# First tile of a hybrid encoder layer: two weight roundings and three FFN down loads issued at other places

## The chip, the cores and the metric

The kernel runs on all 8 NeuronCores of one Trainium2 chip, each with its own half of a sequence: 4 batches of 8192 frames make 8 pieces of 4096 frames. The same program runs on every core. The metric is the device time of the slowest core, in microseconds.

A core has five engines with queues of their own: TensorE (PE, matrix products), VectorE (DVE), ScalarE (ACT), GpSimd (POOL) and SyncE (SP). Here SyncE only issues DMAs, and GpSimd issues DMAs and computes small reciprocal square roots. The engines wait for each other by semaphores.

## The reference

One layer, then a last norm. Cut to what matters:

```
h = rms_norm(x, norm1_g);  proj = h @ w_in              # -> u_A | v_A | x_B | gate_A | gate_B
y_a = gmlp_mixer(u_A, v_A, ...)                         # 128-frame blocks, masked spatial mix
y_b = s5_mixer(x_B, ...)                                # state space scan, then a GLU
merged = sigmoid(gate_A) * (y_a @ w_branch_a) + sigmoid(gate_B) * (y_b @ w_branch_b)
x = x + merged @ w_out
h2 = rms_norm(x, norm2_g)
x = x + (silu(h2 @ w_ffn_gate) * (h2 @ w_ffn_up)) @ w_ffn_down   # 1024 -> 2816 -> 1024
out = rms_norm(x, norm_f_g)
```

x is (4, 8192, 1024) in float32. The weights are float32 too; the kernel rounds them to bfloat16 and multiplies in bfloat16.

## The kernel before

**Tiles.** A core works on its 4096 frames in 8 tiles of 512 (`tt` = 0 to 7). Ahead of them stands a part that runs the state space over the preceding 4096 frames, so that the own tiles start from the right state. A tile has these stages on TensorE: the input projections (`f_half`), the spatial mix, the two branch products with the merge (`mA`, `mB`), the output product (`wo`), and between its pieces the next tile's x_B and v projections; then the FFN: gate and up for f = 0 to 21 (L1079, L1086), in which small products of the next tile's state space stand, and down (L1103) in two halves `h` of 22 steps with 4 matmuls each.

**Weights.** A weight is cut into chunks of 128 x 4096 values (1024 KB in bfloat16; a few are smaller): `("g", fc)` and `("u", fc)` for fc = 0 to 5 are the gate and up weights of four f each (two in fc = 5), `("d", h, i)` for h = 0, 1 and i = 0, 1, 2 are the down weights. The text calls them g0 to g5, u0 to u5, and d00 to d12. All chunks pass through one ring of 5 slots (`ring`, `NRING`), in the order in which TensorE reads them: load number n uses the slot of load n - 5. `refill` (L497) waits until the last reader of load n - 5 is done and, if that one was rounded here, until its store has landed. Around the change the order of loads is: wo0, wo1, wB, v0, v1 (the last three for the next tile), g0, u0, g1, u1, g2, u2, g3, u3, g4, u4, g5, u5, d00, d01, d02, d10, d11, d12.

So g1 takes the slot of wB, u1 that of v0, g2 that of v1, u2 that of g0, u3 that of g1, u4 that of g2, g5 that of u2, u5 that of g3, d00 that of u3, d01 that of g4, d02 that of u4, d10 that of g5, d11 that of u5.

**First tile and later tiles.** The weights lie in DRAM as float32 (`w_f`). In the first tile GpSimd's `cast` (L764) issues a DMA that reads float32 and writes bfloat16 into the ring slot, and SyncE's `keep` (L634) waits until it has landed and stores the slot to `w_d`. Each store counts up the chunk's semaphore `C[s]`. Later tiles, and the down chunks of all tiles, come from `w_d` by SyncE's `load` (L624), which in tiles 0 and 1 waits for `C[s]`. The six down chunks are rounded from DRAM to DRAM by `convert` (L735), four of them long before, d11 and d12 behind the last cast.

**What sets the order.** It is written out by hand: each engine runs its program in the order of the code, and an instruction that waits holds up all behind it on its engine. On GpSimd (`pool_program`, L808 to L831) the first tile's casts stand between the norms; `v_rstd` (L759) waits for VectorE's sums of the next tile's v, which need the v products. On SyncE (`sp_program`, L704 to L717) the stores and loads of the FFN stand one behind another, and after d11 comes `chunks_back` (L594), a store to `y_d`, a wait for its landing, and a load back.

Of the kernel before, what the change touches and what calls it, by code (L numbers as in the profile page):

```python
# [73 lines left out]
def build_program():  # L74
# [113 lines left out]
    def XT_own(tt):  # L188
        return homes(tt)[1].get([4, 512], BF16)
# [307 lines left out]
    def refill(engine, key):  # L497


        n = load_no[key]  # L500
        if n >= NRING:
            s_free, v_free = used_by[n - NRING]
            engine.wait_ge(s_free, v_free)
            last = key_of[n - NRING]
            if converted(last):
                engine.wait_ge(C[weight(last)], 16)
# [9 lines left out]
    def slot(key):  # L516
        return ring[:, load_no[key] % NRING, :]
# [30 lines left out]
    def sp_program(sync):  # L548
# [75 lines left out]
        def load(tt, *what):  # L624

            key = (what[0], tt) + what[1:]
            s = SLOT_NO[what]
            refill(sync, key)
            if tt < 2:
                sync.wait_ge(C[s], 16)  # L630
            size = SLOTS[s][1]
            sync.dma_start(out=slot(key)[:, 0:size], in_=w_d[s, :, 0:size]).then_inc(landed[key][0], 16)
# [38 lines left out]
        for tt in range(NTILES):  # L671
            if tt:
                for h in range(6):
                    load(tt, "f", h)
                for b in range(4):
                    store(tt - 1, b)
            if tt < LAST:
                for b in range(4):
                    load_x(tt + 1, b)
            take = load if tt else (lambda _, *what: keep(*what))  # L680
            for half in range(2):
                take(tt, "mA", half)
                take(tt, "mB", half)
            if tt < LAST:
                sync.wait_ge(E_f, 24 * tt + 24)
                for b in range(4):
                    s, v = rows_ready(n_norm1(tt + 1, b))
                    sync.wait_ge(s, v)
                    sync.dma_start_transpose(out=hTa[:, :, b * 128:(b + 1) * 128], in_=hb[:, b, :]).then_inc(L_hT[b], 16)
            if tt:  # L690
                if tt < LAST:
                    load(tt + 1, "wB")
                take(tt, "wo", 0)
            else:
                take(tt, "wo", 0)
                load(tt + 1, "wB")
            take(tt, "wo", 1)
            if tt < LAST:
                for h in range(2):
                    load(tt + 1, "v", h)  # L700
            if tt == 0:
                chunks_out(sync, NTILES + 1, XT_own(1))
                chunks_in(NTILES + 1, U_own(1))
            for fc in range(6):  # L704
                take(tt, "g", fc)
                if fc == 1 and 0 < tt < LAST:
                    chunks_in(NTILES + tt + 1, U_own(tt + 1))
                take(tt, "u", fc)
                if fc == 0 and 0 < tt < LAST:
                    chunks_out(sync, NTILES + tt + 1, XT_own(tt + 1))  # L710
            for h in range(2):
                for i in range(3):
                    if (h, i) == (1, 2) and tt < LAST:
                        chunks_back(tt + 1)
                    load(tt, "d", h, i)
            if tt < LAST:
                load(tt + 1, "glu")  # L717
        for b in range(4):
# [5 lines left out]
    def pool_program(g):  # L724
# [34 lines left out]
        def v_rstd(tt, b):  # L759
            i = 4 * tt + b  # L760
            g.wait_ge(V_vs, 3 * i + 3)
            rsqrt(rs_v[:, b:b + 1], ms_v[:, b:b + 1]).then_inc(P_v, 1)

        def cast(*keys):  # L764

            for what in keys:
                key = (what[0], 0) + what[1:]
                s = SLOT_NO[what]
                refill(g, key)
                size = SLOTS[s][1]  # L770
                g.dma_start(out=slot(key)[:, 0:size], in_=w_f[s, :, 0:size]).then_inc(landed[key][0], 16)
# [36 lines left out]
        for tt in range(NTILES + 1):  # L808
            if tt:
                for b in range(4):  # L810
                    g.wait_ge(A_fsq, 4 * (tt - 1) + b + 1)
                    if tt >= 2:
                        g.wait_ge(V_out, 4 * (tt - 2) + b + 1)
                    rsqrt(rs_f[:, b:b + 1], ms_f[:, b:b + 1]).then_inc(P_f, 1)
            if tt == NTILES:
                break
            if tt < LAST:
                for b in range(4):
                    norm(n_norm1(tt + 1, b))
            if tt == 0:  # L820
                cast(("wo", 1))
            for b in range(4):
                norm(n_norm2(tt, b))
            if tt == 0:
                cast(("g", 0), ("u", 0))
            if tt < LAST:
                for b in range(4):
                    v_rstd(tt + 1, b)
            if tt == 0:
                cast(*[(k, fc) for fc in range(1, 6) for k in "gu"])  # L830
                convert(("d", 1, 1), ("d", 1, 2))  # L831


# [1107 lines left out]
```

## Time and profile before

| | |
|---|---|
| three runs, slowest core | 2122.09, 2124.55, 2126.22 us; median 2124.55 |
| the profiled execution | 2124.5 us |
| its spans | core 5: 2122.5 us (the slowest, profiled below); others 2105.3 to 2116.7 |
| mean granted TensorE clock | 0.960 (core 5) to 0.968 (core 0) |
| TensorE busy | 1938.2 us, 91% of the span |
| VectorE, ScalarE, GpSimd busy | 53%, 30%, 12% |
| DMA | 383.88 MB, mean 181 GB/s |
| chain that ended last | TensorE 77%, VectorE 8%, DMA 8%, issue 4% |

TensorE's share is high everywhere except in the first part of the run. The chain names DMA with 8%, and half of that is the line `DMA arena<-w_f`, the casts out of the float32 weights. How to read the rows further below: a time at the start of a row is counted from the first instruction of the span; L12 is line 12 of the kernel; `arena` is the whole of SBUF, `ps` PSUM; `w_f`, `w_d`, `y_d`, `xt_d` are DRAM tensors. In brackets at a row's end stands how long the engine was idle before it, and what ended that. "x8" is the number of instructions merged into a row.

### The profile page before, as it was taken

What the parts mean: (1) busy time and instruction counts of PE and PEld (TensorE: products, weight loads), DVE (VectorE), ACT (ScalarE), POOL (GpSimd) and SP (SyncE); (2) the same over time, 40 slices, a digit from 0 to 9 for tenths busy, and PEclk for the clock granted to TensorE, in tenths of its full rate; (3) what the DMA queues carried; (4) which work ended last, traced back from release to release, by engine and by line L of the source; (5) the groups of instructions that cost most, each with busy time, mean ns of one, the idle gap of its engine ahead of it and who ended that gap; (6) DMA issues with size and microseconds to landing.
All of it is one profiled execution on the core that took longest, in us unless ns stands there. A gap on an engine that the chain in (4) does not pass through costs nothing.

```text
span 2122.5 us, 33381 instructions; the slowest of 8 cores (2105.3 to 2122.5 us)
## 1 busy us (share of the span) xinstructions
PE 1938.2 (91%) x10756; PEld 925.0 (44%) x10756; DVE 1126.7 (53%) x2064; ACT 642.6 (30%) x1103; POOL 248.9 (12%) x389
## 2 busy tenths in 40 slices
PE   2697676967999999999999999999999999999897
PEld 1363332433444444444444444444444444444443
DVE  7876884344174825573556446552657173825312
ACT  6663221411234214321433232413242234213210
POOL 6661001100011001000110001000010011000001
PEclk9788897988999999999999999999999999999999
DMA  8969669699564356635664465545744565364332
GB/s 249 208 162 229 160 144 209 187 198 224 208 236 164 134 191 206 215 114 188 218 198 149 159 225 164 177 149 192 235 142 151 193 227 181 104 215 162 136 133 96
DMA packets 123222, 383.88 MB, mean 181 GB/s; under 512 B 42672, under 2 KB 67632, under 8 KB 91696
## 3 DMA queue, kind: packets, MB, share of 16 engines
q1 hardware_dynamic: 108656, 343.47, 48.3%
q0 software_dynamic: 5040, 33.56, 10.5%
q10 hardware_dynamic: 9360, 4.72, 0.9%
q8 instruction: 94, 1.54, 0.3%
q14 instruction: 72, 0.59, 0.1%
HBM read 351.57 MB, written 62.13 MB: 195 GB/s over the span
## 4 chain that ended last, share of the span: by engine, by line
PE 77%; DVE 8%; DMA 8%; issue 4%; ACT 2%; POOL 1%; DVEq 0%; SPq 0%; POOLq 0%; ACTq 0%
PE ps L939 14%; PE ps L1103 14%; PE ps L1086 12%; PE ps L1079 12%; PE ps L1059 5%; PE ps L1039 5%; DMA arena<-w_f 4%; PE ps L868 3%; PE ps L876 3%; PE ps L1046 2%; DVE arena L1380 2%; DMA arena<-norm_g 1%; PE ps L929 1%; DMA xt_d<-arena 1%; DMA arena<-w_d 1%
## 5 line engine op out<-in xcount | busy, mean ns | idle before, releaser
L1086 PE MATMUL ps<-arena 128*128 128x512 bf16 x1408 | 337.9, 383 | 18.3 <-DMA arena<-w_f 18.3
L939 PE MATMUL ps<-arena 128*128 128x512 bf16 x1536 | 344.3, 383 | 8.6 <-DVE arena L1613 8.2
L1079 PE MATMUL ps<-arena 128*128 128x512 bf16 x1408 | 337.3, 383 | 7.8 <-DMA arena<-w_f 6.4
L1103 PE MATMUL ps<-arena 128*128 128x512 bf16 x1408 | 306.7, 380 | 6.6 <-DMA arena<-w_d 6.6
L747 POOL TENSOR_TENSOR arena<-arena 128x1 f32<-128x1 f32 x160 | 51.9, 325 | 1654.5 <-ACT arena L1123 1462.9
L1123 ACT ACTIVATE arena<-arena 128x1024 bf16<-128x1024 f32 x160 | 168.8, 1055 | 215.9 <-DVE arena L1750 132.0
L1354 ACT ACTIVATE arena<-ps 128x512 f32<-128x512 f32 x176 | 104.4, 597 | 426.3 <-PE ps L1079 395.8
L939 PEld LDWEIGHTS ps<-arena 128*128 128x128 bf16 x1536 | 149.6, 99 | 188.5 <-issue 19.8
L1086 PEld LDWEIGHTS ps<-arena 128*128 128x128 bf16 x1408 | 138.6, 99 | 189.5 <-issue 27.0
L1813 DVE TENSOR_TENSOR arena<-arena,ps 128x512 bf16<-128x512 f32 x176 | 119.7, 686 | 184.3 <-PE ps L1086 182.0
L1103 PEld LDWEIGHTS ps<-arena 128*128 128x128 bf16 x1408 | 137.7, 98 | 172.3 <-issue 8.7
L1079 PEld LDWEIGHTS ps<-arena 128*128 128x128 bf16 x1408 | 135.4, 99 | 166.1 <-issue 14.4
L1822 DVE TENSOR_TENSOR arena<-arena,ps 128x512 f32<-128x512 f32 x64 | 39.7, 682 | 285.3 <-PE ps L1103 285.3
L876 PE MATMUL ps<-arena 128*128 128x512 bf16 x512 | 129.1, 406 | 5.4 <-ACT arena L1152 5.4
L1039 PE MATMUL ps<-arena 128*128 128x512 bf16 x512 | 123.1, 384 | 3.3 <-DVE arena L1679 3.3
L1059 PE MATMUL ps<-arena 128*128 128x512 bf16 x512 | 116.6, 386 | 5.2 <-DMA arena<-w_f 4.5
L1221 ACT ACTIVATE arena<-ps 128x512 bf16<-128x512 f32 x128 | 76.2, 595 | 148.9 <-PE ps L939 148.9
L868 PE MATMUL ps<-arena 128*128 128x512 bf16 x512 | 116.8, 384 | 0.0
L749 POOL TENSOR_TENSOR arena<-arena 128x1 f32<-128x1 f32 x160 | 103.3, 646 | 23.8 <-POOL arena L747 1.5
L1687 DVE SCALAR_TENSOR_TENSOR arena<-arena 128x1024 bf16<-128x1024 f32 x64 | 81.4, 1280 | 40.4 <-POOL arena L749 38.3
L853 PE MATMUL ps<-arena 128*128 128x128 bf16 x544 | 46.3, 235 | 61.7 <-POOL arena L783 36.9
L1744 DVE SCALAR_TENSOR_TENSOR arena<-arena 128x1024 f32<-128x1024 f32 x32 | 41.1, 1285 | 98.1 <-POOL arena L749 98.1
(148 smaller groups left out, 2028.5 us busy)
## 6 DMA issues: line engine op xcount, KB each, us to landing
arena<-w_d SPq DMA_DIRECT2D x193, 1024.0 KB, 6.2
arena<-w_f POOLq DMA_DIRECT2D x24, 1024.0 KB, 16.0
w_d<-arena SPq DMA_DIRECT2D x23, 1024.0 KB, 15.1
arena<-w_d SPq DMA_DIRECT2D x35, 512.0 KB, 5.1
arena<-x_prev SPq DMA_DIRECT2D x32, 512.0 KB, 9.0
arena<-x_own SPq DMA_DIRECT2D x32, 512.0 KB, 6.3
out<-arena SPq DMA_DIRECT2D x32, 512.0 KB, 3.0
arena<-w_d SPq DMA_DIRECT2D x16, 768.0 KB, 6.2
```

What stands on the lines that cost most here:

```text
L749: return g.tensor_tensor(out=out, in0=out, in1=nhalf, op=ALU.pow)
L868: t = pe.matmul(bank(key), hTa[:, k, b * 128:(b + 1) * 128], w[:, k, :], start=(k == 0), stop=(k == 7))
L876: t = pe.matmul(bank(key), w[:, k, j * 128:(j + 1) * 128], hT[:, k, :], start=(k == 0), stop=(k == 7))
L939: t = pe.matmul(bank(key), w[:, k, i * 128:(i + 1) * 128], hTa[:, k, :], start=(k == 0), stop=(k == 7))
L1039: t = pe.matmul(bank(key), w[:, k, mm * 128:(mm + 1) * 128], ya[:, k, :], start=(k == 0), stop=(k == 7))
L1059: t = pe.matmul(bank(key), act[:, k, b * 128:(b + 1) * 128], w[:, k, :], start=(k == 0), stop=(k == 7))
L1079: t = pe.matmul(bank(key), w[:, k, ff * 128:(ff + 1) * 128], hTb[:, k, :], start=(k == 0), stop=(k == 7))
L1086: t = pe.matmul(bank(key), w[:, k, ff * 128:(ff + 1) * 128], hTb[:, k, :], start=(k == 0), stop=(k == 7))
L1103: t = pe.matmul(bank(("d", tt, h, b)), act[:, f, b * 128:(b + 1) * 128], w[:, fi, :], start=(f == 0), stop=(f == NF - 1))
L1123: a.activation(out=junk, in_=in_, func=AF.Square, scale=1.0 / 32.0, accum_out=accum).then_inc(done, 1)
L1354: a.activation(out=scr[:, f % 2, :], in_=bank(("g", tt, f)), func=AF.Silu).then_inc(A_g, 1)
L1813: v.tensor_tensor(out=act[:, f, :], in0=scr[:, f % 2, :], in1=bank(("u", tt, f)), op=M).then_inc(V_act, 1)
```

## The change

Two places of the first tile are written in another order; no instruction is added or taken away.

On GpSimd, g1 is issued right behind g0 and u0, ahead of the four `v_rstd`, and u1 ahead of the fourth of them. Before, both stood behind all four.

On SyncE, the loads d00, d01 and d02 no longer stand behind the stores of all rounded chunks, but between the last ones: d00 after the store of g4, d01 after that of u4, d02 after that of g5. The store of u5 comes last.

```diff
--- before.py
+++ after.py
@@ -702,7 +702,11 @@
                 chunks_out(sync, NTILES + 1, XT_own(1))
                 chunks_in(NTILES + 1, U_own(1))
             for fc in range(6):
+                if tt == 0 and fc == 5:
+                    load(tt, "d", 0, 1)
                 take(tt, "g", fc)
+                if tt == 0 and fc >= 4:
+                    load(tt, "d", 0, 2 * (fc - 4))
                 if fc == 1 and 0 < tt < LAST:
                     chunks_in(NTILES + tt + 1, U_own(tt + 1))
                 take(tt, "u", fc)
@@ -712,7 +716,8 @@
                 for i in range(3):
                     if (h, i) == (1, 2) and tt < LAST:
                         chunks_back(tt + 1)
-                    load(tt, "d", h, i)
+                    if h or tt:
+                        load(tt, "d", h, i)
             if tt < LAST:
                 load(tt + 1, "glu")
         for b in range(4):
@@ -822,12 +827,14 @@
             for b in range(4):
                 norm(n_norm2(tt, b))
             if tt == 0:
-                cast(("g", 0), ("u", 0))
+                cast(("g", 0), ("u", 0), ("g", 1))
             if tt < LAST:
                 for b in range(4):
+                    if tt == 0 and b == 3:
+                        cast(("u", 1))
                     v_rstd(tt + 1, b)
             if tt == 0:
-                cast(*[(k, fc) for fc in range(1, 6) for k in "gu"])
+                cast(*[(k, fc) for fc in range(2, 6) for k in "gu"])
                 convert(("d", 1, 1), ("d", 1, 2))
```

GpSimd before, around the next tile's `v_rstd` (each a pair L747, L749). The DMA at 152 is u0; E_x, E_v, E_g and E_u are counts of TensorE's products, V_vs one of VectorE's, P_rs GpSimd's own, C10 and so on are landed stores:

```order
152 L771 DMA arena<-w_f 128x4096 [waits E_wo,C11]
153 L747 TENSOR_TENSOR arena<-arena 128x1 [waits V_vs]
154 L749 TENSOR_TENSOR arena<-arena 128x1 [waits P_rs]
155 L747 TENSOR_TENSOR arena<-arena 128x1 [waits V_vs]
156 L749 TENSOR_TENSOR arena<-arena 128x1 [waits P_rs]
157 L747 TENSOR_TENSOR arena<-arena 128x1 [waits V_vs]
158 L749 TENSOR_TENSOR arena<-arena 128x1 [waits P_rs]
159 L747 TENSOR_TENSOR arena<-arena 128x1 [waits V_vs]
160 L749 TENSOR_TENSOR arena<-arena 128x1 [waits P_rs]
161 L771 DMA arena<-w_f 128x4096 [waits E_x]
162 L771 DMA arena<-w_f 128x4096 [waits E_v] x2
163 L771 DMA arena<-w_f 128x4096 [waits E_g,C15]
```

GpSimd in the changed kernel, the same place (its lines are 5 further down):

```order
152 L776 DMA arena<-w_f 128x4096 [waits E_wo,C11]
153 L776 DMA arena<-w_f 128x4096 [waits E_x]
154 L752 TENSOR_TENSOR arena<-arena 128x1 [waits V_vs]
155 L754 TENSOR_TENSOR arena<-arena 128x1 [waits P_rs]
156 L752 TENSOR_TENSOR arena<-arena 128x1 [waits V_vs]
157 L754 TENSOR_TENSOR arena<-arena 128x1 [waits P_rs]
158 L752 TENSOR_TENSOR arena<-arena 128x1 [waits V_vs]
159 L754 TENSOR_TENSOR arena<-arena 128x1 [waits P_rs]
160 L776 DMA arena<-w_f 128x4096 [waits E_v]
161 L752 TENSOR_TENSOR arena<-arena 128x1 [waits V_vs]
162 L754 TENSOR_TENSOR arena<-arena 128x1 [waits P_rs]
163 L776 DMA arena<-w_f 128x4096 [waits E_v]
```

The cast that waits for E_x (g1) stands ahead of the first pair now, and the first cast that waits for E_v (u1) ahead of the last pair; g2 and all behind it keep their place.

SyncE before, from the store of u3 to `chunks_back`. A store waits for a landed cast (L_c0 to L_c4, one for each ring slot), a load for the last reader of its slot (E_g, E_u), for the store of the chunk that was in it (C22 to C26 are u3, g4, u4, g5, u5), and for the rounding of its own chunk (C27 to C31):

```order
78 L640 DMA w_d<-arena 128x4096 [waits L_c2]
79 L640 DMA w_d<-arena 128x4096 [waits L_c3]
80 L640 DMA w_d<-arena 128x2048 [waits L_c4]
81 L640 DMA w_d<-arena 128x2048 [waits L_c0]
82 L632 DMA arena<-w_d 128x4096 [waits E_u,C22,C27]
83 L632 DMA arena<-w_d 128x4096 [waits E_g,C23,C28]
84 L632 DMA arena<-w_d 128x3072 [waits E_u,C24,C29]
85 L632 DMA arena<-w_d 128x4096 [waits E_g,C25,C30]
86 L632 DMA arena<-w_d 128x4096 [waits E_u,C26,C31]
```

SyncE in the changed kernel:

```order
78 L640 DMA w_d<-arena 128x4096 [waits L_c2]
79 L632 DMA arena<-w_d 128x4096 [waits E_u,C22,C27]
80 L640 DMA w_d<-arena 128x4096 [waits L_c3]
81 L632 DMA arena<-w_d 128x4096 [waits E_g,C23,C28]
82 L640 DMA w_d<-arena 128x2048 [waits L_c4]
83 L632 DMA arena<-w_d 128x3072 [waits E_u,C24,C29]
84 L640 DMA w_d<-arena 128x2048 [waits L_c0]
85 L632 DMA arena<-w_d 128x4096 [waits E_g,C25,C30]
86 L632 DMA arena<-w_d 128x4096 [waits E_u,C26,C31]
```

The loads of d00, d01 and d02 stand one behind each of the stores of g4, u4 and g5, and the stores of g5 and u5 now stand behind waits for E_g and E_u.

## Rows read from the trace of the kernel before

**Rows 1.** Waits of TensorE, whole run, then from 545 us: total, times, longest.

```profile
PE ps L1086 <- DMA arena<-w_f: 18.3, 4, 6.4
...
PE ps L1103 <- DMA arena<-w_d: 6.6, 1, 6.6
PE ps L1079 <- DMA arena<-w_f: 6.4, 1, 6.4
...
PE ps L853 <- DVE arena L1687: 3.8, 2, 2.1
```

**Rows 2.** TensorE's timeline, 411 to 531 us: start, length, instruction, idle before.

```profile
432.35 3.57 PE L1079 MATMUL ps<-arena 128*128 128x512 bf16 x8 [6.35 <-DMA arena<-w_f]
442.13 3.22 PE L1086 MATMUL ps<-arena 128*128 128x512 bf16 x8 [6.21 <-DMA arena<-w_f]
...
461.33 3.01 PE L1086 MATMUL ps<-arena 128*128 128x512 bf16 x8 [3.42 <-DMA arena<-w_f]
...
501.51 3.57 PE L1086 MATMUL ps<-arena 128*128 128x512 bf16 x8 [6.40 <-DMA arena<-w_f]
...
530.60 39.62 PE L1103 MATMUL ps<-arena 128*128 128x512 bf16 x176 [6.65 <-DMA arena<-w_d]
```

**Rows 3.** Table of stretches: us, busy of five engines, TensorE clock, DMA share, GB/s.

```profile
406.00:424.00 18.00, 18.00 (x85) 8.14 (x84) 4.95 (x15) 9.62 (x21) 3.90 (x9) 1.00 0.53 174
424.00:442.00 18.00, 5.57 (x32) 2.13 (x29) 1.92 (x3) 1.79 (x3) 1.05 (x2) 0.70 1.01 161
442.00:512.00 70.00, 57.76 (x324) 26.17 (x325) 42.36 (x89) 10.01 (x17) 3.70 (x7) 0.91 1.02 216
```

**Rows 4.** DMA queues, 442 to 512 us: packets, MB, share of 16 engines.

```profile
q0 software_dynamic: 1155, 7.37, 74.1%
q1 hardware_dynamic: 1047, 7.66, 27.0%
```

**Rows 5.** GpSimd's timeline, 392 to 480 us.

```profile
392.91 1.13 POOL L771 DMA_DIRECT2D arena<-w_f  x2
...
416.01 0.55 POOL L749 TENSOR_TENSOR arena<-arena 128x1 f32<-128x1 f32 x1
...
422.27 1.73 POOL L771 DMA_DIRECT2D arena<-w_f  x3
...
474.61 0.53 POOL L771 DMA_DIRECT2D arena<-w_f  x1 [15.82 <-PE ps L1079]
```

**Rows 6.** TensorE's timeline, 385 to 412 us: xB and v of the next tile.

```profile
389.94 7.07 PE L876 MATMUL ps<-arena 128*128 128x512 bf16 x32
...
401.20 10.52 PE L868 MATMUL ps<-arena 128*128 128x512 bf16 x48
```

**Rows 7.** SyncE's timeline, six short stretches.

```profile
432.28 0.32 SPq L640 DMA_DIRECT2D w_d<-arena  x1
...
442.06 0.32 SPq L640 DMA_DIRECT2D w_d<-arena  x1
...
490.48 0.32 SPq L640 DMA_DIRECT2D w_d<-arena  x1
...
512.33 0.32 SPq L632 DMA_DIRECT2D arena<-w_d  x1
...
527.77 0.69 SPq L599 DMA_DIRECT2D y_d<-arena  x1
...
542.16 0.37 SPq L601 DMA_DIRECT2D arena<-y_d  x1
```

**Rows 8.** Landing of the stores (L640), then the load of d12, last column.

```profile
DMA to landing us min/median/max: 6.6/15.5/25.0
...
arena<-w_d SPq DMA_DIRECT2D x1, 768.0 KB, 7.3
```

**Rows 9.** TensorE's timeline, 754 to 800 us: the second tile's down block.

```profile
754.53 38.15 PE L1103 MATMUL ps<-arena 128*128 128x512 bf16 x176
```

**Rows 10.** TensorE's timeline on core 7, 520 to 560 us.

```profile
524.79 35.52 PE L1103 MATMUL ps<-arena 128*128 128x512 bf16 x152 [10.19 <-DMA arena<-w_d]
```

**Rows 11.** DMA queues, 406 to 424 us.

```profile
q1 hardware_dynamic: 1330, 3.07, 50.5%
```

## The prediction

> **What bounds the kernel now.** I read the waits of TensorE first, for the stretch around the first tile's FFN. There the reader sees three entries, all on a DMA: 18.3 and 6.4 us on casts out of `w_f`, and 6.6 us on a load out of `w_d` [rows 1]. Together that is 31.3 us in which the engine that is busy 91% of the span stands still, in one tile of eight: from 545 us on the longest entry of the same view is 3.8 us, and none is on a DMA. The timeline of TensorE places these waits [rows 2]: 6.35 us before g1 (gate chunk 1), 6.21 before u1, 3.42 before u2, 6.40 before u4, and 6.65 before the first FFN down matmul at 530.60. After a long wait the eight matmuls of a row take 3.57 or 3.22 us, where eight in full flow take 1.73 (38.15 us for 176 in [rows 9]); from 424 to 442 us the granted clock was 0.70 of full speed, and 1.00 before [rows 3].
>
> Then I asked why the casts are late. The table of stretches gives it [rows 3]: from 424 to 512 us the 16 DMA engines are busy all the time (1.01, 1.02). This is a stretch bound by DMA, not by the latency of one transfer. Right ahead of it, from 406 to 424, their share is only 0.53. The queue table of 442 to 512 splits the work [rows 4]: queue q0 (GpSimd's casts) moves 7.37 MB in 74.1% of 70 us, 7.04 us per MB, so 7.4 us for a 1024 KB chunk; q1 (SyncE's) moves 7.66 MB in 27.0%, 2.47 per MB, 2.6 us for a chunk. One cast and one store make 10.0 us. The stores of rounded chunks start when the chunk has landed: g1 at 432.28, u1 at 442.06, and g4 at 490.48, which is six chunks after g1 at 9.7 us each [rows 7]. The sum of the two prices fits the spacing. So TensorE follows the DMA engines here, and what counts is when these are idle and what stands in their line.
>
> **The gate and up roundings, issued sooner.** GpSimd issues g0 and u0 at 392.91 and then waits in the four rstd pairs; the third ends at 416.56, and only at 422.27 does the row of three casts come (g1, u1, g2) [rows 5]. g1 takes the ring slot of the next tile's xB weights, whose last reader is the L876 block that ends at 397.0; u1 takes that of v half 0, whose last reader is the first half of the last v block, some 1.7 us before the block of 401.20 to 411.6 ends [rows 6]. So g1 goes out at about 397.1, behind u0 in the same queue, and u1 at 416.6. No rstd pair is held up: g1's wait ends before the first v block does, u1's before the third pair is done. Nothing is added: both DMAs merely move 25 and 6 us forward.
>
> What they bring is the idle DMA time before 424: 18 us x (1 - 0.53) = 8.5 us [rows 3]. g1's 7.4 us fit into it and 1.1 us of u1. The queue then never runs dry, so every later landing comes 8.5 us sooner and no more, though two waits of 12.6 us stand in front: u1 would land at 433.6 instead of 442.1, and TensorE, which now runs through g1, stands about 6 us before it. Term A is -8.5 us. Its bounds: 0, if the stores of g0 and u0, which share these 18 us, only move back and the later casts with them; and -15.9, both front waits and the slow matmuls behind them (6.35 + 6.21 + 1.8 + 1.5, [rows 2]), if the landings were latency and not throughput. I stay at the value from rows 3, the only one that rests on idle time itself.
>
> **The first down loads, between the stores.** Before, d00 (the first down chunk) is issued behind the store of u5, at 512.33, into a full line, and TensorE has it at 530.60: 18 us [rows 2, 7]. Now SyncE's order is store g4, load d00, store u4, load d01, store g5, load d02, store u5. d00 waits for the last matmul on u3, whose slot it takes, and for u3's store. With term A, the store of g4 goes out at 482.0, u3's last matmul ends at about 484, and u3's store, issued one spacing before g4's, lands 15.5 us later [rows 8], at 487. So d00 goes at 487 and lands by 505, even with 18 us. The last gate and up matmul ended at 530.60 - 6.65 = 523.95, so the wait of 6.65 is gone with a margin of over 10 us. Term C is -6.7 us. With it goes the slow start: the down block takes 39.62 us after its wait and 38.15 in the second tile, which has none [rows 2, 9]. Term D is -1.5.
>
> The price: d00 now stands ahead of u4 in the DMA engines, and TensorE waits for u4. That is 2.6 us of DMA work [rows 4], bounded by 0 (if it is served behind u4) and 2.6. I take the whole: term B is +2.6. d01 and d02 are issued after u4 has landed and cost the gate and up part nothing; the conversions of two down chunks, issued on GpSimd behind u5, stay where they were.
>
> In the Trainium skill, "DMA: Bandwidth & Descriptors", section on queues, rings and completion order, each DMA engine takes turns between its queue rows, one packet from each. By that rule d00 is served beside the casts that were issued before it, and is nearly through when u4 lands: B = 2.6. If the order of issue decided, u4's cast, issued at 474.61 [rows 5] and now 8.5 us sooner, would be ahead of d00, B would be 0 and the sum 2107.8. The rows side with the rule as far as they go: stores land in 15.5 us in the median [rows 8] while two or three casts wait in the other queue.
>
> **What is late next.** TensorE would end gate and up at 523.95 - 8.5 + 2.6 = 518.05. d01 waits for the gate matmul of f = 19, behind which five eight-matmul groups of 1.73 and one small group stand, so it goes at 508.9; a landing after 15.5 to 18 us is 524.4 to 526.9. It is needed 32 matmuls of 0.216 after the start, at 525.0. That is a wait of 0 to 1.9; I take 0, as the conversions leave the line earlier too. The same skill page (section on the anatomy of one DMA) puts a lone transfer at about 2 us plus bytes over 436 GB/s, an estimate of 4.4 us for a chunk, and d01 would be in time by far; the trace, 18 us for d00 in a full line, does not agree, so I keep the 1.9.
>
> Behind d01's wait stand the stores of g5 and u5, and behind these d10, d11, the exchange through `y_d`, and d12. u5's store now waits for d02, which waits for f = 19's up matmul, 510.6. Its landing at 526.1 releases d11 and then the `y_d` store, which went at 527.77 before; its return took 14.4 us, to 542.16 [rows 7]. So these come only 1.7 us sooner while TensorE comes 12.6 sooner. d12, issued at 541, lands 7.3 us later [rows 8], at 548.3; it is needed after 38 of the 44 steps of 0.864, at 550.9. A slack of 2.6 us remains.
>
> **Sum.** -8.5 + 2.6 - 6.7 - 1.5 = -14.1 us, on the core that ended last. The profiled execution took 2124.5 us (core 5: 2122.5), and the median of the runs is 2124.55, so nothing has to be converted: 2110.4. Behind the down block TensorE does not wait for DMA, and it keeps what it gained. The other cores have the same waits; core 7 even 10.19 us before its down block [rows 10]. They gain at least as much and end below core 5, so core 5 still sets the time.
>
> **Rivals.** (1) The front waits are latency, and all of them goes: A = -15.9, B = 0, so -24.1 and 2100.4. For it: g1 was issued only 10 us before it landed. Against: DMA share 1.01 over all of 424 to 442 [rows 3]. Chance 0.12. (2) The idle time is filled, but gains nothing for u4, as more of the stores and the `xt_d` load collide with g1 and give it back: A = 0, -5.6, 2118.9. For it: SyncE has 3.07 MB of its own in these 18 us [rows 11]. Against: those only share engines, and the sum of work is the same. Chance 0.12. (3) Slower: SyncE's line, held by d01 and d02, makes d12 late, one mechanism with a price of 1 us for each beyond the slack of 2.6. With the longest store landing, 25.0 instead of 15.5 [rows 8], it is 6.9 us late and the time 2117.2. It turns to slower than before once it is more than 16.7 us late, and over 0.2% (about 4.2 us, what a measurement of this kernel can tell from no change) at 21 us; the rival is that case, 2129. That needs both the store and the exchange through `y_d` at 25 us and more, in a stretch where the casts leave the line earlier than before. Chance 0.03. (4) The change does not do what it says: a queue serves in order, so u1 moved alone brings nothing, and if g1 is held as well (its cast served only after 424) just -5.6 remains, as in (2); chance 0.03.
>
> The forecast, 2110.4, has 0.70. Its own range is 2106 to 2114, from d01's 1.9, B at 0 and one or two us in A. For 8 in 10 with part of (1) and (2): 2104 to 2117. Faster by over 0.2% is forecast, (1), (2) nearly whole: 0.91. Within 0.2%: 0.06, from the upper part of (2) and (4). Slower: 0.03, (3).
>
> **What would show it.** Right: the share of 406 to 424 rises to about 1; no wait before g1, one of some 6 us before u1; u4 about 6 us sooner; no wait before the first down matmul and a down block of about 38 us. Wrong: A, if g2 to u4 keep their old times or come 12 and more sooner; B, if u4 is delayed by more than 3 us beside g4; C, if a wait of several us appears at d01 or d12 inside the down block; the whole, if another core now ends last with waits that these rows do not show.

## The result and the profile after

The changed kernel is faster: the ratio of its runs to those of the kernel before is 0.9951, with a 95% interval of 0.9936 to 0.9966, from 33 runs of each. The medians are 2120.36 and 2128.24 us. The forecast was 2110.4 from 2124.55, a gain of 14.1 us; the measured gain is 10.4 us (7.2 to 13.6). Its direction was right, its size too large, and 2120.36 lies above the range of 2104 to 2117. Part of that is the base: the ratio on the three runs that were known gives 2114.1, and the kernel before was 3.7 us slower in the median of its 33 runs than in those three. (These medians are over all runs, among them some that were disturbed on one die; the ratios leave those out.)

The profiled execution took 2120.36 us, core 5 2118.4 of it, the others 2093.8 to 2112.1. The waits of TensorE on core 5, total, times, longest (the lines are 7 further down than before: L1093 is the up product, L1110 the down product, L1066 the output product of the stage ahead):

```profile
PE ps L1093 <- DMA arena<-w_f: 15.8, 4, 5.3
PE ps L1066 <- DMA arena<-w_f: 15.6, 1, 15.6
...
PE ps L1110 <- DMA arena<-w_d: 5.1, 1, 5.1
```

The cast waits of gate and up fell from 24.7 to 15.8 us against [rows 1]. The wait before the down block is gone, but one of 5.1 us stands inside it. L1066 waited 15.6 us for wo1, where the kernel before had 4.5 us, in a stage that no edit touches: the FFN of core 5 began at 420.76 us, 9.2 later than before. Over the seven profiles whose code ahead of the FFN is the same but for g1's cast, issued 14 us before it, the mean start of the 8 cores is 402.1 to 407.1 us, single cores 393.5 to 420.8. That spread hides the gain in one core's span, so all readings below are taken from the first gate product of a core.

The timeline of TensorE on core 5 (start, length, instruction, idle before):

```profile
442.28 3.57 PE L1093 MATMUL ps<-arena 128*128 128x512 bf16 x8 [5.34 <-DMA arena<-w_f]
...
462.53 2.92 PE L1093 MATMUL ps<-arena 128*128 128x512 bf16 x8 [3.91 <-DMA arena<-w_f]
...
481.52 1.89 PE L1093 MATMUL ps<-arena 128*128 128x512 bf16 x8 [2.40 <-DMA arena<-w_f]
...
500.54 3.37 PE L1093 MATMUL ps<-arena 128*128 128x512 bf16 x8 [4.11 <-DMA arena<-w_f]
...
522.15 7.07 PE L1110 MATMUL ps<-arena 128*128 128x512 bf16 x32
534.28 33.22 PE L1110 MATMUL ps<-arena 128*128 128x512 bf16 x144 [5.07 <-DMA arena<-w_d]
```

Against [rows 2]: no wait before g1; 5.34 before u1, 3.91 before u2, 2.40 before u3, 4.11 before u4. u4 is used 79.8 us after the first gate product, before 90.0. The down block starts without a wait at 522.15, but stops after 32 matmuls, for 5.07 us and with the slow restart behind it: that is d01. From first gate product to the end of the down block core 5 needs 146.6 us, before 158.5: 11.9 less.

The table of stretches, as in [rows 3]. As the FFN begins 9.2 us later here, 415.2 to 433.2 is the stretch that answers to 406 to 424 before:

```profile
406.00:424.00 18.00, 18.00 (x97) 8.64 (x95) 2.85 (x9) 9.78 (x21) 2.01 (x5) 1.00 0.97 186
415.20:433.20 18.00, 18.00 (x85) 8.17 (x84) 4.93 (x15) 9.61 (x21) 3.32 (x8) 1.00 0.90 208
424.00:442.00 18.00, 12.94 (x74) 5.93 (x72) 5.42 (x12) 6.57 (x12) 3.65 (x8) 0.93 0.95 235
442.00:512.00 70.00, 59.30 (x332) 26.97 (x333) 43.02 (x94) 10.15 (x17) 3.75 (x7) 0.92 1.01 215
512.00:531.00 19.00, 17.22 (x94) 7.85 (x92) 6.22 (x13) 2.39 (x4) 0.00 (x0) 1.00 1.01 195
531.00:545.00 14.00, 10.71 (x41) 4.54 (x42) 0.00 (x0) 0.00 (x0) 0.00 (x0) 0.76 0.93 302
```

At the same place of the FFN the share is 0.90 where it was 0.53. So 6.7 of the 8.5 us of idle time were filled. In the mean of the cores the idle time there fell from 8.1 to 2.5 us.

SyncE on core 5: load from `xt_d`, store g4, load d00, store u4, load d01, store to `y_d`, load from it:

```profile
424.49 0.32 SPq L591 DMA_DIRECT2D arena<-xt_d  x1
...
491.79 0.32 SPq L640 DMA_DIRECT2D w_d<-arena  x1
...
499.28 0.32 SPq L632 DMA_DIRECT2D arena<-w_d  x1
...
500.47 0.32 SPq L640 DMA_DIRECT2D w_d<-arena  x1
...
513.39 0.32 SPq L632 DMA_DIRECT2D arena<-w_d  x1
...
539.18 0.38 SPq L599 DMA_DIRECT2D y_d<-arena  x1
...
547.65 0.37 SPq L601 DMA_DIRECT2D arena<-y_d  x1
```

GpSimd: g0 and u0, g1, u1, u2, and the two conversions of d11 and d12:

```profile
402.11 1.13 POOL L776 DMA_DIRECT2D arena<-w_f  x2
406.77 0.53 POOL L776 DMA_DIRECT2D arena<-w_f  x1 [3.53 <-PE ps L883]
...
425.72 0.59 POOL L776 DMA_DIRECT2D arena<-w_f  x1
...
434.00 0.54 POOL L776 DMA_DIRECT2D arena<-w_f  x1 [1.86 <-DMA w_d<-arena]
...
493.64 1.07 POOL L744 DMA_DIRECT2D w_d<-w_f  x2
```

g1 and u1 go out where they were expected, 14.0 us before and 5.0 us after the first gate product. But g1 has landed 2.6 us after that product, so GpSimd's queue is empty until u1 goes out. d01 goes out at 513.39, as soon as its slot is free, and TensorE has it at 534.28. From 513 to 535 us the DMA engines carry this (queues: packets, MB, share; then the landing of d01):

```profile
q0 software_dynamic: 295, 1.80, 60.2%
q1 hardware_dynamic: 502, 3.01, 39.8%
...
arena<-w_d SPq DMA_DIRECT2D x1, 1024.0 KB, 20.6
```

60% of the engines' time is GpSimd's queue, and nearly all of that the two conversions, as u5 has landed at 514.9.

### The profile page after: what moved, and what is told of

It is laid out like the page before. It is cut to its first block, busy times and chain, and to the rows that moved or that the text cites. A ratio compares the mean times of both kernels' runs of the same rounds, so it can differ in the third digit from the quotient of the medians.

```text
span 2118.4 us, 33381 instructions; the slowest of 8 cores (2093.8 to 2118.4 us)
## 1 busy us (share of the span) xinstructions
PE 1934.9 (91%) x10756; PEld 924.4 (44%) x10756; DVE 1127.8 (53%) x2064; ACT 642.6 (30%) x1103; POOL 249.3 (12%) x389
## 4 chain that ended last, share of the span: by engine, by line
PE 77%; DMA 12%; DVE 3%; issue 3%; ACT 2%; POOL 2%; SPq 0%; DVEq 0%; POOLq 0%; ACTq 0%
PE ps L946 15%; PE ps L1110 14%; PE ps L1093 13%; PE ps L1086 13%; PE ps L1066 5%; PE ps L1046 5%; DMA arena<-w_f 4%; DMA xt_d<-arena 4%; PE ps L875 3%; PE ps L883 3%; PE ps L1053 2%; DMA arena<-norm_g 1%; PE ps L936 1%; DMA arena<-w_d 1%; POOL arena L788 1%
## 5 line engine op out<-in xcount | busy, mean ns | idle before, releaser
L1093 PE MATMUL ps<-arena 128*128 128x512 bf16 x1408 | 336.8, 382 | 15.8 <-DMA arena<-w_f 15.8
L1110 PE MATMUL ps<-arena 128*128 128x512 bf16 x1408 | 307.3, 381 | 5.1 <-DMA arena<-w_d 5.1
L1093 PEld LDWEIGHTS ps<-arena 128*128 128x128 bf16 x1408 | 138.3, 98 | 185.2 <-issue 21.8
L1110 PEld LDWEIGHTS ps<-arena 128*128 128x128 bf16 x1408 | 137.7, 98 | 171.3 <-issue 8.2
L1066 PE MATMUL ps<-arena 128*128 128x512 bf16 x512 | 115.5, 383 | 17.6 <-DMA arena<-w_f 15.6
L860 PE MATMUL ps<-arena 128*128 128x128 bf16 x544 | 45.9, 234 | 55.5 <-POOL arena L788 38.8
L1757 DVE SCALAR_TENSOR_TENSOR arena<-ps,arena 128x512 f32<-128x512 f32 x64 | 44.2, 691 | 95.7 <-PE ps L1066 95.7
## 6 DMA issues: line engine op xcount, KB each, us to landing
arena<-w_f POOLq DMA_DIRECT2D x24, 1024.0 KB, 16.5
```

The costliest lines, as they stand in the source:

```text
L1066: t = pe.matmul(bank(key), act[:, k, b * 128:(b + 1) * 128], w[:, k, :], start=(k == 0), stop=(k == 7))
L1093: t = pe.matmul(bank(key), w[:, k, ff * 128:(ff + 1) * 128], hTb[:, k, :], start=(k == 0), stop=(k == 7))
L1110: t = pe.matmul(bank(("d", tt, h, b)), act[:, f, b * 128:(b + 1) * 128], w[:, fi, :], start=(f == 0), stop=(f == NF - 1))
```

## The experiments

The ratios are to the kernel before, timed beside each version. The readings come from one profile each: means over the 8 cores of the time from the first gate product to the first down product (gate and up, with the wait for d00), of the down block, of their sum, of the waits for `xt_d` in it, and of the time at which u4's cast lands, counted from the first gate product. Single cores differ by several us, so differences under 2 us in these means are not read.

| kernel | ratio (95%) | gate+up | down | sum | xt_d | u4 |
|---|---|---|---|---|---|---|
| before | 1 | 118.3 | 40.3 | 158.6 | 0 | 85.0 |
| changed | 0.9951 (0.9936 to 0.9966) | 102.0 | 44.2 | 146.3 | 1.6 | 78.3 |
| e3: changed, again | 0.9951 (0.9927 to 0.9975) | 103.0 | 45.5 | 148.5 | 2.4 | 80.0 |
| e1: GpSimd part | 0.9994 (0.9964 to 1.0024) | 115.3 | 40.0 | 155.3 | 3.8 | 81.7 |
| e2: SyncE part | 0.9964 (0.9946 to 0.9981) | 106.9 | 45.9 | 152.8 | 0 | 85.7 |
| e7: changed, u1 as before | 0.9949 (0.9926 to 0.9972) | 103.1 | 46.3 | 149.4 | 0 | 82.0 |
| e6: changed, d00 behind u4 | 0.9946 (0.9929 to 0.9964) | 108.3 | 40.1 | 148.5 | 2.5 | 79.7 |
| e5: before, conversions early | 0.9935 (0.9914 to 0.9956) | 106.2 | 38.0 | 144.2 | 0 | 85.3 |
| e9: e5 and SyncE part | 0.9921 (0.9906 to 0.9935) | 106.3 | 38.0 | 144.3 | 0 | 85.4 |
| e11: e5 and GpSimd part | 0.9913 (0.9890 to 0.9936) | 101.5 | 38.0 | 139.5 | 3.9 | 80.0 |
| e4: changed, conversions early | 0.9903 (0.9866 to 0.9939) | 100.7 | 38.0 | 138.7 | 3.1 | 80.2 |
| e8: e4, g1 later | 0.9917 (0.9896 to 0.9938) | 101.0 | 38.0 | 139.0 | 0 | 79.8 |
| e10: e4, stores first | 0.9914 (0.9885 to 0.9942) | 99.0 | 38.0 | 137.0 | 11.6 | 78.4 |
| e12: e8, stores first | 0.9900 (0.9873 to 0.9927) | 99.5 | 38.0 | 137.5 | 3.7 | 78.7 |

The store of u4 is no measure of its landing once d00's load stands ahead of it. In the changed kernel core 7 uses u4 from 482.76 us, 79.9 us after its first gate product, but SyncE issues the store 6 us later, behind the load of d00, which had to wait for u3's store to land:

```profile
482.76 3.57 PE L1093 MATMUL ps<-arena 128*128 128x512 bf16 x8 [5.23 <-DMA arena<-w_f]
...
488.38 0.32 SPq L632 DMA_DIRECT2D arena<-w_d  x1
488.80 0.50 SPq L640 DMA_DIRECT2D w_d<-arena  x1
```

### The two parts apart, and the whole again

**GpSimd part alone.** SyncE's lines are those of the kernel before:

```diff
             for fc in range(6):
-                if tt == 0 and fc == 5:
-                    load(tt, "d", 0, 1)
                 take(tt, "g", fc)
-                if tt == 0 and fc >= 4:
-                    load(tt, "d", 0, 2 * (fc - 4))
...
-                    if h or tt:
-                        load(tt, "d", h, i)
+                    load(tt, "d", h, i)
```

> Only the GpSimd part of the change: g1 and u1 are cast sooner, the down loads stay behind all stores. Theory (the stage is bound by the DMA engines, and filled idle time is what pays): the stretch from the first gate matmul to the first down matmul, 118.3 us in the mean of the cores before and 102.0 with the whole change, comes to 108 to 111, with a wait of 7 to 13 us before the first down matmul as before and a down block of 39.5 to 40.5; the kernel gains 7 to 10 us (ratio 0.995 to 0.997). Rival (the parts only pay together, because the casts' gain is eaten by the line in front of d00): 115 us or more, gain under 3 us.

Measured: gate and up 115.3 us, 3.0 less than before, and no gain that the kernel's time shows. u4 lands 3.3 us sooner, not 8.5. The theory's 108 to 111 us was missed. The rival's numbers fit, but not its reason: the mean wait for d00 is 11.8 us, as before, so nothing was eaten there; the casts themselves came less sooner than forecast.

**SyncE part alone.** GpSimd's casts as before:

```diff
-                cast(("g", 0), ("u", 0), ("g", 1))
+                cast(("g", 0), ("u", 0))
...
-                    if tt == 0 and b == 3:
-                        cast(("u", 1))
...
-                cast(*[(k, fc) for fc in range(2, 6) for k in "gu"])
+                cast(*[(k, fc) for fc in range(1, 6) for k in "gu"])
```

> Only the SyncE part of the change: d00, d01 and d02 between the last stores, the casts as before. Theory: the wait before the first down matmul (11.8 us in the mean of the cores) goes nearly whole, d00's share of the DMA engines costs up to 2.6 us before u4, and a wait for d01 of 3 to 7 us appears inside the down block: first gate to first down matmul 106 to 110 us, down block 42 to 45, kernel faster by 3 to 7 us (ratio 0.9965 to 0.9985). Rival (d01's wait comes only from the compression by the sooner casts): down block at 40 us, kernel faster by 8 us and more.

Measured: as the theory has it, with the cost a little beyond its edge (down block 45.9 us, where it named 42 to 45). 11.4 us less before the down block, which is the whole mean wait for d00 (11.8), and 5.6 us more inside it, from a wait for d01 of 2.3 to 8.4 us on every core. So d01's wait comes from this part and needs no sooner casts.

**The changed kernel again.**

> The changed kernel once more, beside the others on the same chip. Both theories: ratio 0.9936 to 0.9966 as before; first gate to first down matmul about 102 us in the mean, down block about 44 with a wait for d01 (or d00 and d01) on every core; start of the FFN within the spread of the other profiles, if its 5 us later start in the first profile (407.1 us against 402.1) was chance.

Measured: the same ratio, sum 148.5 us, and its FFN starts at 404.2 us in the mean, where the first profile has 407.1; the same kernel gave both. The parts' 3.3 and 5.8 us add up to 9.1, the whole has 12.3 and 10.1.

### Why d01 is late

**Conversions early**, on the changed kernel and, as e5, on the kernel before:

```diff
         cast(("f", 3), ("f", 4), ("f", 5), ("glu",))
+        convert(("d", 1, 1), ("d", 1, 2))
         cast(("mA", 0), ("mB", 0), ("mA", 1), ("mB", 1), ("wo", 0))
...
-                convert(("d", 1, 1), ("d", 1, 2))
```

> The changed kernel, and the DRAM-to-DRAM roundings of d11 and d12 moved from behind the cast of u5 to behind the cast of the GLU weights, some 200 us sooner, where the DMA engines idle. Theory (d01 lands late because these two roundings, 1.75 MB at about 7 us per MB, share the engines with it): the waits inside the down block fall from 4 to 9 us to under 1.5, the block to 39.5 to 40.5 in the mean, and the kernel gains 4 to 6 us over the changed one (ratio 0.992 to 0.993 to the kernel before). Rival (d01 is late because it can be issued only when the gate product of f = 19 is done, and any transfer then takes 15 to 20 us): the down block stays at 43 to 45 us and the gain over the changed kernel is under 1.5 us.

> The kernel before, with only the DRAM-to-DRAM roundings of d11 and d12 moved some 200 us forward. Theory (they share the DMA engines with d00, which waits behind the last stores): the wait before the first down matmul, 11.8 us in the mean of the cores before, shrinks by 3 to 7 us, the gate and up part is else as before; the kernel gains 3 to 6 us. Rival (d00's lateness is its place behind the stores alone): the wait stays at 10 to 13 us and the kernel within 1.5 us.

Measured: with the change (e4) the down block is 38.0 us on all 8 cores, without any wait for DMA. The kernel gains 0.48% more than e3, timed beside it, though the two intervals overlap; the sum is 9.8 us less. That is more than the theory's 4 to 6, and the rival (43 to 45 us) is out. Core 3 of it, a wait for `xt_d` and the whole down block:

```profile
421.32 0.21 PE L911 MATMUL ps<-arena 128*128 128x64 bf16 x1 [7.20 <-DMA arena<-xt_d]
...
502.68 38.15 PE L1110 MATMUL ps<-arena 128*128 128x512 bf16 x176
```

176 matmuls in one row, 38.15 us as in [rows 9]; in the kernel before it begins slowly after a wait, in the changed one it is broken by one. On the kernel before (e5) the same move brings 14.4 us of the sum, more than the change under study: the wait before the down block goes (one core keeps 0.23 us), and the slow restart with it. The theory for e5 named 3 to 7 us off this wait, and all 11.8 went. d00 stands behind all stores here and is in time, so it was the conversions in its line that made it late. The time that they moved into was partly idle: on core 5 of the kernel before the DMA share was 0.73 from 280 to 300 us and 0.46 from 300 to 320, and in e5 it is 0.99 and 1.01.

**Each part on top of e5.** e9 adds the SyncE part, e11 the GpSimd part.

> The variant with the early roundings of d11 and d12 and the SyncE part, but the casts of g1 and u1 where they were in the kernel before. Theory: without the sooner casts the front waits for g1 and u1 are back, the gate and up part takes 103.5 to 107 us instead of 100.7, no wait inside the down block (38.0 us); 3 to 5 us slower than the variant with all three, since the sooner casts alone brought 3.0 us. Rival (the idle 8.5 us count in full here): 109 us, 8 us slower.

> The kernel before with early roundings of d11 and d12 and only the GpSimd part of the change (all down loads behind the stores). Theory (once the two roundings are out of the line, the last loads come in time wherever they stand): no wait over 1 us before or in the down block, first gate to first down matmul 100 to 102 us, the same time within 2 us as the variant with both parts, 2104 to 2112 us. Rival (d00 between the stores still pays): a wait of 3 us or more before the first down matmul, 3 us slower.

Measured: the SyncE part then brings nothing (144.3 against 144.2 us), the GpSimd part 4.7 us, and both 5.5. e9's theory holds for the stretch (106.3 us), and e9 has 5.6 us more than e4 in the sum, where it named 3 to 5. e11's holds but for one core, which has a wait of 1.41 us for the down loads where it named none over 1.

### Why the sooner casts bring less than 8.5 us

**d00 behind u4**, for the price of d00:

```diff
+                take(tt, "g", fc)
                 if tt == 0 and fc == 5:
-                    load(tt, "d", 0, 1)
-                take(tt, "g", fc)
-                if tt == 0 and fc >= 4:
-                    load(tt, "d", 0, 2 * (fc - 4))
+                    load(tt, "d", 0, 2)
...
                 take(tt, "u", fc)
+                if tt == 0 and fc == 4:
+                    load(tt, "d", 0, 0)
+                    load(tt, "d", 0, 1)
```

> The changed kernel with the load of d00 moved behind the store of u4, so that it cannot share the DMA engines with the cast of u4. The forecast's term B (d00 costs u4 2.6 us): u4 lands 2 to 2.6 us sooner, but d00 lands later, so the stretch from first gate to first down matmul is the same or 1 us shorter. Rival (B is near 0, the casts lose nothing to a load in the other queue): u4 lands at the same time within 1 us. In both the whole kernel is within 2 us of the changed one; the reading is in the trace.

Measured: u4 lands at 79.7 us, with d00 ahead of its store at 78.3 and 80.0. The other pairs that differ in d00's place give 0.7 (e2 and before), 0.2 (e4 and e11) and 0.1 (e9 and e5). All are under 2 us, so no price of d00 shows, and the rival has it. The reason is in the issues: d00 goes out only when u3's store has landed, in the changed kernel between 1.8 us before u4's landing and 7.1 us after it, in e2 and e9 at most 3.4 us before. It hardly meets u4's cast. The forecast of the stretch failed: gate and up became 5 to 6 us longer, as the wait for d00 was back with 2.7 to 9.3 us, and d01's wait was gone. The sum is the same.

So u4 comes sooner by what the casts bring: 6.7 and 5.0 us in the two profiles of the changed kernel, 3.3 in e1, 5.3 in e11 against e5. Where the rest stays, one core of e1 shows. SyncE's store to `xt_d` and its load from there, core 5, kernel before:

```profile
397.84 0.37 SPq L544 DMA_DIRECT2D xt_d<-arena  x1
408.46 0.32 SPq L591 DMA_DIRECT2D arena<-xt_d  x1
```

And in e1, the same two on core 5, where g1's cast runs beside them:

```profile
394.86 0.37 SPq L544 DMA_DIRECT2D xt_d<-arena  x1
413.98 0.32 SPq L591 DMA_DIRECT2D arena<-xt_d  x1
```

The load waits for the store to land: 10.6 us before, 19.1 here. Behind it on SyncE stand the stores of g0 and u0, and u2's cast waits for g0's store, whose ring slot it takes. GpSimd in e1, core 5, the cast of u2:

```profile
437.92 0.54 POOL L771 DMA_DIRECT2D arena<-w_f  x1 [17.94 <-DMA w_d<-arena]
```

It goes out 29.3 us after the first gate product; in the kernel before it was 12.9 on every core. g2 has landed by then, and GpSimd's queue is empty. TensorE on this core waits for `xt_d` and later, as before, for d00:

```profile
427.69 0.21 PE L906 MATMUL ps<-arena 128*128 128x64 bf16 x1 [5.14 <-DMA arena<-xt_d]
...
527.30 41.08 PE L1105 MATMUL ps<-arena 128*128 128x512 bf16 x176 [9.58 <-DMA arena<-w_d]
```

In the profile of the changed kernel u2's cast goes out 12.9, 29.8, 20.8, 17.8, 25.9, 13.2, 12.9 and 22.8 us after the first gate product on cores 0 to 7. On the four where it is over 20, u4 lands at 80.8 us in the mean, on the other four at 75.7; that is 5.7 and 7.9 us sooner than on the same cores in the profile before. The six profiles with both casts early and the stores in the old order (changed, e3, e1, e6, e11, e4) show it best: on the 21 cores where u2's cast goes out by 17.8 us, u4 lands at 75.7 us in the mean, on the 27 where it goes out at 20.8 or later at 83.3, and before it was 85.0. This is a relation between cores and no experiment; the experiment follows. Core 5, on which the forecast was made, has 13.2, and there every landing from u1 to g4 is 7.9 to 9.1 us sooner, and u4's 10.2: on that core the forecast's 8.5 for the casts came true.

**Stores first.** SyncE stores g0 and u0 ahead of the load from `xt_d`:

```diff
-                chunks_in(NTILES + 1, U_own(1))
...
                 take(tt, "u", fc)
+                if tt == 0 and fc == 0:
+                    chunks_in(NTILES + 1, U_own(1))
```

> The variant with early roundings of d11 and d12 and the whole change, and on SyncE the stores of g0 and u0 ahead of the load from xt_d (before, they stand behind it). Theory (the sooner cast of g1 pays only about half of the forecast because it slows the xt_d store from 11.6 to 18 us, SyncE holds the stores of g0 and u0 behind it, and u2's cast waits for g0's store, so that GpSimd's queue runs dry): u2's cast is issued by 14 us after the first gate matmul on all cores instead of 14 to 26, u4 lands 2 to 5 us sooner (83.5 us after the first gate matmul without the reorder), first gate to first down matmul 97 to 99.5 us instead of 100.7, kernel faster by 1 to 4 us more; the wait for xt_d may grow. Rival (the DMA engines are full anyway, the order of the stores does not matter): u4 at 82 to 85 us, 100 to 102 us, no gain.

Measured: u2's cast goes out at 12.9 to 13.9 us on all 8 cores, so it was the order on SyncE that held it. u4 lands only 1.8 us sooner than in e4, at 78.4 and not at 75.7: the theory's 2 to 5 us did not come. GpSimd on core 0, the cast of u2:

```profile
420.81 0.54 POOL L777 DMA_DIRECT2D arena<-w_f  x1 [1.62 <-DMA w_d<-arena]
```

TensorE on the same core, the wait for `xt_d` and the down block:

```profile
439.61 0.21 PE L912 MATMUL ps<-arena 128*128 128x64 bf16 x1 [17.83 <-DMA arena<-xt_d]
...
509.18 38.15 PE L1111 MATMUL ps<-arena 128*128 128x512 bf16 x176
```

But now the load from `xt_d` is the late one: 11.6 us in the mean, 17.83 here, in place of most cast waits. The sum is 1.7 us less, under what these means can tell, and the kernel's time does not show it.

**g1 later**, ahead of the third rstd pair, alone (e8) and with the stores first (e12):

```diff
-                cast(("g", 0), ("u", 0), ("g", 1))
+                cast(("g", 0), ("u", 0))
...
-                    if tt == 0 and b == 3:
-                        cast(("u", 1))
+                    if tt == 0 and b >= 2:
+                        cast(("g", 1) if b == 2 else ("u", 1))
```

> The variant with the early roundings of d11 and d12, and g1 issued ahead of the third rstd pair (some 7 us later than in the changed kernel, after the xt_d store has landed), u1 still ahead of the fourth. Theory (g1's cast slows the xt_d exchange, 10.6 us before and 17 to 19 with the change, and the state products then wait for xt_d on about half of the cores): the store to xt_d lands in 9 to 12 us again, no wait for xt_d over 1 us on any core, the idle DMA time is filled nearly as before; first gate to first down matmul 97 to 99.5 us in the mean (100.7 in the variant with g1 early), gain of 1 to 3 us. Rival (xt_d's wait only stands in place of one for u1, g1 had better be early): 101 to 103 us, slower by 0 to 2 us than the variant with g1 early.

> g1 issued ahead of the third rstd pair, early roundings of d11 and d12, the down loads between the stores, and the stores of g0 and u0 ahead of the load from xt_d. Theory: with g1 later, the xt_d store lands in 12 us and the stores of g0 and u0 were in time without the reorder (issued 1.4 us before the first gate matmul), so the reorder brings nothing here: 100 to 102 us for first gate to first down matmul, the time within 1.5 us of the variant without it. Rival (stores first pay in themselves): 98 us or less.

Measured: e8 has no wait for `xt_d`, and still the sum of e4 (139.0 and 138.7). My theory that this wait costs 1 to 3 us fell; the rival, that it stands in place of one for u1, holds. In e12 u2's cast goes out at 12.9 us on all 8 cores and u4 lands at 78.7 us, 1.1 sooner than in e8; 1.5 us in the sum is not to be told from nothing. Gate and up took 99.5 us, between the theory's 100 to 102 and the rival's 98. The theory's reason, that the stores were in time without the reorder, held on six of the 8 cores of e8; on two of them u2's cast went out at 24.4 and 21.0 us. e12 has the lowest ratio, 0.9900, with a median of 2105.96 us, but its interval overlaps those of e4, e8, e10 and e11. e12's interval ends below that of the changed kernel, so this version is faster than both it and the kernel before; those of the other four touch its lower end.

**u1 as before, g1 early:**

```diff
-                    if tt == 0 and b == 3:
-                        cast(("u", 1))
...
-                cast(*[(k, fc) for fc in range(2, 6) for k in "gu"])
+                cast(("u", 1), *[(k, fc) for fc in range(2, 6) for k in "gu"])
```

> The changed kernel without the sooner cast of u1: g1 early, u1 behind the fourth rstd pair as before. Forecast's claim (a queue serves in order and g1 keeps it busy past u1's issue, so u1's 6 us bring nothing or little): u1 and all behind it land within 1.5 us of where they land in the changed kernel, first gate to first down matmul 102 to 104 us, ratio as the changed kernel within 0.1%. Rival (the queue is free when u1 is issued): g2 to u4 land 3 to 6 us later, 105 us or more.

Measured: the ratio is 0.9949, as in the changed kernel, but the landings are not within the 1.5 us that the forecast's claim named. u1 lands at 25.4 us in the mean instead of 18.3 and 18.5, g2 at 33.8 instead of 27.4 and 28.0, u4 at 82.0 instead of 78.3 and 80.0. So the queue was free when u1 was issued, as the rival has it, and 2.0 to 3.7 us of its 5.7 us sooner issue are left at u4; gate and up took 103.1 us, not the rival's 105 or more. The sum, 149.4 us, is 3.1 and 0.9 above the two profiles of the changed kernel; the kernel's time does not show it.

## Why the prediction was right and wrong, step by step

- **The stage is bound by the DMA engines** [rows 3, 4]: right. e5 shows it best, where 1.75 MB of conversions moved out of the stretch are worth 14.4 us.
- **Term A, -8.5 us.** Right on core 5, and 3.3 to 6.7 in the means: e1 against before gives 3.3, e11 against e5 5.3, e4 against e9 5.2, the changed kernel 6.7 and, in e3, 5.0. The step that failed is "the queue then never runs dry". It ran dry twice. g1 had landed at 2.6 us on core 5 (3.4 in the mean) and u1 went out at 5.0; e7 shows that u1's own issue counts. And I had counted the DMA time of the `xt_d` exchange and of the stores, but not that SyncE issues them one behind another, so that a slower exchange holds g0's store and this holds u2's cast. Rival (2) named that collision and priced it at the whole 8.5.
- **Term B, +2.6 us.** Nothing came of it. The forecast had d00 issued at 487, 75.4 us after the first gate product and some 8 us ahead of u4's landing. It went out at 78.5, as u3's store took 17.7 us to land and not 15.5, and u4 landed at 79.6.
- **Term C, -6.7 us.** Right on core 5. The other cores had 8.7 to 15.3 us there, as I noted for core 7, and lost most of it; three of them kept 5.6 to 6.5. On these three d00 went out 5.8 to 7.1 us after u4 had landed, as u3's store took 25.0 to 27.5 us.
- **Term D, -1.5 us, and the wait for d01, set to 0.** This is the step that cost the forecast. The down block of core 5 grew by 5.7 us, by 3.9 in the mean and by 5.2 in e3, where 1.5 less was forecast. It is d01's wait, 5.07 us on core 5, which I had seen, bounded by 1.9 us and then set to 0 "as the conversions leave the line earlier too". They were issued 8 us sooner relative to the FFN, but they were not through. d01 was issued 8.8 us before the down block began, 9.1 in the forecast, and took 20.6 us to land instead of the 15.5 to 18 from the rows. The bound should have been made from the work in the line: an estimate with the prices of [rows 4] has 12.9 us for the two conversions, 2.6 each for d01 and u4's store and 1.3 for g5's, together 19.4. With the conversions out of the line (e4) the wait is gone on all cores; with the casts late and the conversions in it (e2) it is there on all.
- **The sum.** Gate and up of core 5 became 17.6 us shorter where A, B and C made 12.6, and the down block was 7.2 us worse than D. So that the total came near on this core is in part luck: two errors stood against each other.
- **Turns of the queues.** Term B rested on the rule in the Trainium skill, "DMA: Bandwidth & Descriptors", section on queues, rings and completion order, that each DMA engine takes packets from its queue rows in turn. The runs decide nothing on it, as d00 met u4's cast for 3.6 us at most in any version, and the pairs give -1.4 to 0.7 us. The estimate of 4.4 us for a lone transfer comes from the same page's section on the anatomy of one DMA, where it is made for a DMA that GpSimd issues, and SyncE issues d01. No run here shows a lone transfer; d01 took 20.6 us in the full line on core 5, and 7.7 to 9.7 in the means of the versions without the conversions.
- **d12 and rival (3).** No wait: the `y_d` store went at 539.18 and was back after 8.5 us, not 14.4, in an emptier line: SyncE's queue moved 2.00 MB from 539 to 548 us, before 5.04 MB from 527 to 542.
- **The slowest core.** Core 5 again in this profile, but its FFN began 9.2 us later than before, in a place that no edit touches; e3's profile has core 5 last too, and in most other runs of the changed kernel another core ended last.

Summed for core 5 the forecast had -14.1 us and the FFN lost 11.9; in the mean of the cores it lost 12.3 and 10.1, and the kernel 10.4. What is not settled: why the exchange through `xt_d`, 512 KB, takes 18 us beside three casts, whether e12 is better than e4, and why u4 does not land at 75.7 us in e10, where no cast of u2 is held.

## What to carry to other kernels

Where a stretch is bound by the DMA engines, ask first what in their line could be done elsewhere: two conversions that nobody waited for cost this stretch as much as all the misplaced loads and casts (14.4 us against 12.3 and 10.1), and moving them over 200 us forward into partly idle time made the reordering of the down loads needless. A transfer that is moved forward into idle time slows what shares that time, and if an engine issues its DMAs in order, the slowed one holds all behind it, up to a ring slot that another queue waits for. A load that is made to arrive in time uncovers the next one; bound that one by the work queued ahead of it, not by the landing time of the one before. And take a landing from the wait that it ends or from the transfer itself: the next instruction of the issuing engine may be held by something else.

## What the runs showed of the hardware

On core 5 the 1024 KB load d01 took 18.0 us in the kernel before and 20.6 in the changed one; beside it, 60% of the engines' time went to GpSimd's queue. The 512 KB store to `xt_d` took 10.6 us beside two casts and 19.1 beside three (10.1 to 12.6 and 16.5 to 21.7 over the cores of the kernel before and of e1). A 1024 KB store, u3's, took 16.5 to 27.5 us over the cores of the changed kernel. A wait of 5 us in the down block costs more than itself: the block of core 5 took 45.2 us where 38.0 and 5.1 make 43.1, and the granted clock from 531 to 545 us was 0.76 of full speed (last row of the table of stretches), against 1.00 from 512 to 531.
